# A new order for the LayerNorm stage, the merge gates through tanh, and earlier loads and halos in an eight-core decoder layer

## The diff under test

In the LayerNorm stage the squares, sums, gates and silus of the tiles are interleaved in another order, and the gates A of chunks 4 to 7 move one step later. Both merge gates are computed as tanh of half the argument; the multiplications add 1 to it, and the factor one half goes into the first residual gate. The halos of the width-31 convolution are written chunk by chunk, and the first two GLUs stand after the third and the fifth `rx` step. The first tile of x for the second half is loaded, squared and summed during `ffn` of the first half, and normed ahead of the last group of `down`. The samples' part of the norm is done by three VectorE instructions over all eight channel chunks in place of three per chunk. Some lines that only follow from this (the halved bias, the wait for the state's halo, a new address for CSB) are left out below.

```diff
-        for k in range(5):
+        for k in range(4):
             self.ada(8 + k)
             self.ada(k)
             self.nrm(0, 1, 0, k)
         self.sq(0, 1, 1)
         self.stat(0, 1, 1)
-        for k in range(5):
+        for k in range(4):
             self.nrm(0, 1, 1, k)
-        for k in range(5, 8):
+        for k in range(4, 8):
             self.ada(8 + k)
             self.ada(k)
             for t in range(2):
                 self.nrm(0, 1, t, k)
+        self.nrms(0, 1)
...
     def mix(self, p):
         nt = len(TILES[p])
...
                 if j + 1 < len(TILES[p - 1]):
                     self.sq(p - 1, 3, j + 1)
                 self.fin(p - 1, j)
-        self.step("conf0", p)
-        self.glu(p, 0)
-        self.bounce(p, 0, None)
-        self.glu(p, 1)
-        self.bounce(p, 1, None)
+            if j in (2, 4):
+                ch = j // 2 - 1
+                self.step("halo", p, ch)
+                self.glu(p, ch)
+                self.bounce(p, ch, None)
         self.mx(p, 0)
         for j in range(9):
+            if j < 2:
+                for ch in range(2 + 3 * j, 5 + 3 * j):
+                    self.step("halo", p, ch)
             self.rnn(p, j)
             if j < 8:
                 self.conv(p, j)
@@ -326,24 +344,27 @@
                 self.bounce(p, j + 2 if j < 6 else None, j)
             if 1 <= j <= 3:
                 self.rx(p, j + 6)
-            if j > 4:
-                self.mga(p, j - 1)
+            if j > 5:
+                self.mga(p, j - 2)
             adas(3)
         self.lnsq(p, 0)
         self.rnn(p, 9)
-        split = ([0, 1], [2, 3]) if nt == 2 else ([0], [1], [2, 3])
-        for t in range(nt):
-            if t > 0:
-                self.lnsq(p, t)
-            self.lnstat(p, t)
-            for f in split[t]:
-                self.mga(p, f)
-            for ch in range(8):
-                a = self.step("ln", p, ch, t)
-                a.stt = [self.nst - 2, self.nst - 1]
-                self.gt(a)
-            if t == 0:
-                self.step("scan", p, 9)
+        self.mga(p, 7)
+        self.lnstat(p, 0)
+        self.step("scan", p, 9)
+        self.lnsq(p, 1)
+        self.mga(p, 0)
+        self.lnstat(p, 1)
+        self.ln(p, 0)
+        self.mga(p, 1)
+        if nt == 3:
+            self.lnsq(p, 2)
+            self.lnstat(p, 2)
+        self.ln(p, 1)
+        self.mga(p, 2)
+        self.mga(p, 3)
+        if nt == 3:
+            self.ln(p, 2)
         self.step("xload", p)
         for f in range(8):
             self.proj("co", p, f, ("w_co", f))
...
                 self.stat(p, 2, nt - 1)
+                if p == 0:
+                    self.nrms(p, 2)
                 for ch in range(8):
                     self.nrm(p, 2, nt - 1, ch)
...
+            if p + 1 < NPASS and n == 17:
+                self.step("xn", p + 1, 0, 0)
+            if p + 1 < NPASS and n == 22:
+                self.sq(p + 1, 1, 0)
+            if p + 1 < NPASS and n == 23:
+                self.stat(p + 1, 1, 0)
         self.mul(p, 23)
         self.down(p, 1, 7)
         if p + 1 < NPASS:
             nn = len(TILES[p + 1])
-            for t in range(nn):
+            for t in range(1, nn):
                 self.step("xn", p + 1, 0, t)
+            for ch in range(8):
+                self.nrm(p + 1, 1, 0, ch)
             for f in range(8):
                 self.down(p, 2, f)
-                if f >= 1 and f - 1 < nn:
-                    self.sq(p + 1, 1, f - 1)
-                if f >= 2 and f - 2 < nn:
-                    self.stat(p + 1, 1, f - 2)
+                if f >= 4 and f - 3 < nn:
+                    self.sq(p + 1, 1, f - 3)
+                if f >= 5 and f - 4 < nn:
+                    self.stat(p + 1, 1, f - 4)
                     for ch in range(8):
-                        self.nrm(p + 1, 1, f - 2, ch)
+                        self.nrm(p + 1, 1, f - 4, ch)
             self.sq(p, 3, 0)
...
+    FS = alloc("FS", [128, 8, NS * TS], F32, at=rat + 20 * 2 * NCMAX)
     XN = [[alloc("XN00", [128, 8, 512], F32, at=yat), alloc("XN01", [128, 8, 512], F32, at=rat)],
-          [alloc("XN10", [128, 8, 384], F32, at=yat), alloc("XN11", [128, 8, 384], F32, at=rat),
-           alloc("XN12", [128, 8, 384], F32, at=rat + 12288)]]
+          [alloc("XN10", [128, 8, 384], F32, at=rat), alloc("XN11", [128, 8, 384], F32, at=rat + 12288),
+           alloc("XN12", [128, 8, 384], F32, at=yat)]]
...
-            return lambda k, tl: g.wait_ge(*C.at("H", p, which, k, tl.t))
+            def ready(k, tl):
+                g.wait_ge(*C.at("H", p, which, k, tl.t))
+                if tl.ns:
+                    g.wait_ge(*C.at("H s", p, which))
+            return ready
...
+                if i // 8 == 2:
+                    g.wait_ge(*C.at("HBA"))
+                    e.activation(out=MOD[:, i, :], in_=ps1(s.ps[0], 17), func=AF.Identity, bias=HBA[:, i - 16:i - 15], scale=0.5).then_inc(
+                        C.sems["act_mod"], C.up("act_mod", "bank free", s.ps[0]))
...
                     g.wait_ge(*C.at("mga", p, i, c.t))
-                    e.activation(out=c.of(YA[:, i, :]), in_=c.ps, func=AF.Sigmoid).then_inc(C.sems["act_merge"], C.up("act_merge", "gate a", p, i))
+                    e.activation(out=c.of(YA[:, i, :]), in_=c.ps, func=AF.Tanh, scale=0.5).then_inc(C.sems["act_merge"], C.up("act_merge", "gate a", p, i))
...
                     g.wait_ge(*C.at("mgb", p, i, tl.t))
-                    e.activation(out=GT[n % 4][:, 0:tl.cn], in_=ps1(b, tl.cn), func=AF.Sigmoid).then_inc(C.sems["act_merge"], C.up("act_merge", "bank free", b))
+                    e.activation(out=GT[n % 4][:, 0:tl.cn], in_=ps1(b, tl.cn), func=AF.Tanh, scale=0.5).then_inc(C.sems["act_merge"], C.up("act_merge", "bank free", b))
...
-                if tl.ns:
-                    o = tl.pn
-                    tbs = by_sample(tb[:, o:o + NS * TS])
-                    e.tensor_tensor(out=tb[:, o:o + NS * TS], in0=src[:, o:o + NS * TS], in1=rs[:, o:o + NS * TS], op=ALU.mult).then_inc(
-                        C.sems["dve_norm"], C.up("dve_norm", "normed", p, s.which, i))
-                    g.wait_ge(*C.at("normed", p, s.which, i))
-                    e.tensor_tensor(out=tbs, in0=tbs, in1=mod_s(sc, i), op=ALU.mult).then_inc(
-                        C.sems["dve_norm"], C.up("dve_norm", "scaled s", p, s.which, i))
-                    g.wait_ge(*C.at("scaled s", p, s.which, i))
-                    g.wait_ge(*C.at("mod", sh * 8 + i))
-                    e.tensor_tensor(out=by_sample(H[:, i, tl.c0 + o:tl.c0 + tl.cn]), in0=tbs, in1=mod_s(sh, i), op=ALU.add).then_inc(
-                        C.sems["dve_norm"], C.up("dve_norm", "H s", p, s.which, i))
                 e.scalar_tensor_tensor(out=tb[:, 0:tl.pn], in0=src[:, 0:tl.pn], scalar=mod_p(sc, i), in1=rs[:, 0:tl.pn], op0=ALU.mult, op1=ALU.mult).then_inc(
                     C.sems["dve_norm"], C.up("dve_norm", "scaled", p, s.which, i, s.t))
-                if i == 7:
+                if i == 7 and not tl.ns:
                     C.also(("scaled", p, s.which, i, s.t), "STAT read", n)
                     if s.which == 1:
                         C.also(("scaled", p, s.which, i, s.t), "nrm read", p, s.t)
+            elif kind == "nrms":
+                tl = TILES[p][1]
+                sc, sh = (1, 0) if s.which == 1 else (4, 3)
+                n = s.stt[0]
+                o = tl.pn
+                src = XN[p][1][:, :, o:tl.cn] if s.which == 1 else X[:, :, tl.c0 + o:tl.c0 + tl.cn]
+                g.wait_ge(*C.at("rstd", n))
+                if s.which == 2:
+                    g.wait_ge(*C.at("yb", p, 7, 1))
+                e.tensor_tensor(out=FS, in0=src, in1=STAT[n % 4][:, o:tl.cn].unsqueeze(1).to_broadcast([128, 8, NS * TS]), op=ALU.mult).then_inc(
+                    C.sems["dve_norm"], C.up("dve_norm", "normed", p, s.which))
+                g.wait_ge(*C.at("normed", p, s.which))
+                for ch in range(8):
+                    g.wait_ge(*C.at("mod scale", sc * 8 + ch))
+                    g.wait_ge(*C.at("mod", sh * 8 + ch))
+                fs = FS.rearrange("p c (s t) -> p c s t", t=TS)
+                e.tensor_tensor(out=fs, in0=fs, in1=MOD[:, sc * 8:sc * 8 + 8, 0:16].unsqueeze(3).to_broadcast([128, 8, NS, TS]), op=ALU.mult).then_inc(
+                    C.sems["dve_norm"], C.up("dve_norm", "scaled s", p, s.which))
+                g.wait_ge(*C.at("scaled s", p, s.which))
+                e.tensor_tensor(out=H[:, :, tl.c0 + o:tl.c0 + tl.cn].rearrange("p c (s t) -> p c s t", t=TS), in0=fs,
+                                in1=MOD[:, sh * 8:sh * 8 + 8, 0:16].unsqueeze(3).to_broadcast([128, 8, NS, TS]), op=ALU.add).then_inc(
+                    C.sems["dve_norm"], C.up("dve_norm", "H s", p, s.which))
+                C.also(("H s", p, s.which), "STAT read", n)
+                if s.which == 1:
+                    C.also(("H s", p, s.which), "nrm read", p, 1)
...
```

(55 more changed lines are left out.)

## What the kernel has to compute

```python
h = _rmsnorm(x, g_norm1) * (1 + scale1) + shift1            # shift, scale, gate from silu(c) @ w_ada + b_ada
z = h @ w_in    # [conf_v 1024 | conf_g 1024 | rnn_x 1280 | rnn_gate 1280 | mg_a 1024 | mg_b 1024]
u = conf_v * sigmoid(conf_g)
u = causal_dwconv(conf_buf, u, w_conf_dw)                   # width 31
u = silu(layernorm(u)); y_a = u @ w_conf_out
xr = causal_dwconv(rconv_buf, rnn_x, w_rnn_conv)            # width 4
r, ig = sigmoid(blockdiag(xr, w_rg)), sigmoid(blockdiag(xr, w_ig))
a = exp(-8 * r * softplus(-lru_lambda)); bx = sqrt(1 - a*a) * ig * xr
hs = linear_scan(a, bx, h0); y_b = (hs * gelu(rnn_gate)) @ w_rnn_out
x = x + gate1 * ((sigmoid(mg_a) * y_a + sigmoid(mg_b) * y_b) @ w_out)
h = _rmsnorm(x, g_norm2) * (1 + scale2) + shift2
up = causal_dwconv(ffn_buf, h @ w_up, w_ffn_dw)             # width 3, 6144 columns
g, v = split(up)
x = x + gate2 * ((gelu(g) * v) @ w_down); y = rmsnorm(x, g_final)
```

## Where the time went without the edit

| what | value |
|---|---|
| time, median of 3 runs | 1533.79 us (1529.72 to 1662.4) |
| the profiled execution, its own time | 1537.55 us |
| its span on the slowest core (core 1) | 1536.2 us |
| TensorE matmuls, busy | 1319.9 us (86%) |
| VectorE, busy | 987.1 us (64%) |
| ScalarE, busy | 857.9 us (56%) |
| GpSimd, busy | 473.2 us (31%) |
| mean granted TensorE clock of that core | 0.941 |

### Its profile

How to read it: one execution, slowest core, us unless ns; L and a number is a source line. 1 busy time by engine, 2 the same in 40 slices (tenths; PEclk the granted TensorE clock), 3 DMA queues, 4 the chain that set the end, 5 groups by cost and what they waited for, 6 DMA issues and landing times.

```text
span 1536.2 us, 22704 instructions; the slowest of 8 cores (1519.1 to 1536.2 us)
## 1 busy us (share of the span) xinstructions
PE 1319.9 (86%) x7500; PEld 702.6 (46%) x7500; DVE 987.1 (64%) x1208; ACT 857.9 (56%) x1197; POOL 473.2 (31%) x834
## 2 busy tenths in 40 slices
PE   1585998757999799999789898983999999999996
PEld 1233455322444244444245565541566556666663
DVE  1483665347665699888378466537566559776675
ACT  3544676695104676556383676898411487545543
POOL 3165364200111264443114443310011126423320
PEclk9997999887999899999899999986899999999998
DMA  9945977934544166544825644744244234454443
GB/s 198 193 60 107 158 126 148 167 63 128 87 78 76 22 110 98 80 71 78 190 40 139 121 95 94 146 73 137 39 68 78 42 55 72 68 76 62 69 90 124
DMA packets 109265, 150.63 MB, mean 98 GB/s; under 512 B 40560, under 2 KB 56176, under 8 KB 108864
## 3 DMA queue, kind: packets, MB, share of 16 engines
q0 software_dynamic: 58304, 99.05, 41.5%
q1 hardware_dynamic: 50848, 50.14, 11.5%
HBM read 225.18 MB, written 22.94 MB: 162 GB/s over the span
## 4 chain that ended last, share of the span: by engine, by line
PE 57%; DVE 11%; ACT 11%; DMA 8%; issue 7%; POOL 5%; DVEq 0%; ACTq 0%; SPq 0%; POOLq 0%
PE psb L655 54%; POOL UC L1275 3%; DMA WB<-w_in 2%; DMA WB<-w_ada 2%; DVE FT L1058 2%; DMA U<-u 2%; DMA XN<-xT 1%; PE psb L718 1%; DVE GT L1039 1%; DVE GT L1142 1%; ACT SQ L791 1%; PE psb L684 1%; DVE BR L1111 1%; ACT H L809 1%; ACT SQ L897 1%
## 5 line engine op out<-in xcount | busy, mean ns | idle before, releaser
L655 PE MATMUL psb<-H,WB 128*128 128x384 bf16 (+1 forms) x4000 | 782.9, 355 | 46.2 <-ACT H L809 28.1
L655 PEld LDWEIGHTS psb<-H,WB 128*128 128x128 bf16 x4000 | 395.1, 99 | 410.8 <-issue 93.3
L1183 DVE SCALAR_TENSOR_TENSOR FT<-UPB,PV,FT 128x896 f32<-128x896 bf16 (+2 forms) x288 | 274.4, 972 | 85.8 <-ACT FT L948 54.9
L946 ACT ACTIVATE UPB<-psb 128x128 bf16<-128x128 f32 (+5 forms) x175 | 117.9, 674 | 149.7 <-PE psb L655 149.0
L655 PE MATMUL psb<-GV,WB 128*128 128x384 bf16 (+1 forms) x960 | 184.6, 350 | 1.3 <-DVE GV L1190 1.3
L948 ACT ACTIVATE FT<-psb,PV 128x128 f32<-128x128 f32 (+5 forms) x175 | 149.9, 857 | 19.0 <-DVE GV L1190 19.0
L655 PEld LDWEIGHTS psb<-GV,WB 128*128 128x128 bf16 x960 | 94.3, 98 | 85.2 <-issue 4.6
L1275 POOL CAST UC<-FT 128x896 bf16<-128x896 f32 (+2 forms) x24 | 79.8, 3462 | 151.0 <-DVE FT L1067 151.0
L982 DVE SCALAR_TENSOR_TENSOR X<-psb,MOD,X 128x384 f32<-128x384 f32 (+4 forms) x113 | 90.5, 817 | 36.1 <-PE psb L655 35.8
L1219 POOL DMA_DIRECT2D WB<-w_in x104 | 56.5, 551 | 160.8 <-PE psb L655 134.9
L935 ACT ACTIVATE GT<-psb 128x384 f32<-128x384 f32 (+1 forms) x40 | 21.2, 533 | 150.0 <-PE psb L655 150.0
(11 more groups left out here) (130 smaller groups left out, 1633.8 us busy)
## 6 DMA issues: line engine op xcount, KB each, us to landing
WB<-w_in POOLq DMA_DIRECT2D x104, 256.0 KB, 7.3
WB<-w_up POOLq DMA_DIRECT2D x96, 256.0 KB, 4.3
WB<-w_ada POOLq DMA_DIRECT2D x48, 256.0 KB, 10.8
WB<-w_dn POOLq DMA_DIRECT2D x48, 256.0 KB, 4.9
WB<-w_ro POOLq DMA_DIRECT2D x32, 160.0 KB, 4.2
XN<-xT SPq DMA_DIRECT2D x3, 1536.0 KB, 22.2
X<-xT SPq DMA_DIRECT2D x1, 4608.0 KB, 17.1
yT<-X SPq DMA_DIRECT2D x3, 1536.0 KB, 5.9
```

The source lines that it names most:

```text
L655: mm = e.matmul(ps1(n, tl.cn), lhsT=wb(m)[:, k, :], rhs=rhs(x, tl), start=x == 0, stop=x == len(ks) - 1)
L946: e.activation(out=windows(UPB[:, s.sl, :], 2, c, 2), in_=c.ps, func=AF.Copy).then_inc(C.sems["act_up"], C.up("act_up", "UPB", p, i))
L1183: e.scalar_tensor_tensor(out=c.of(f), in0=windows(UPB[:, s.sl, :], 2, c, tap), scalar=pv("wfd", i * 3 + tap), in1=c.of(f), op0=ALU.mult, o ...
```

## A guess before measuring

TensorE was taken to bound the kernel in the merge and channel-mixing stages, the change acting at four seams where it stands still. Gains summed to 51 us, less 8, giving 1490 us, between 1466 and 1514.

## Measured

Faster: a run takes 1.0% less time than it did.

| what | before | after |
|---|---|---|
| time, median of 5 runs | 1535.23 us | 1517.83 us |
| ratio, with its 95% interval | | 0.9898 [0.9874, 0.9922] |
| span of the profiled execution, slowest core | 1536.2 us | 1516.3 us |
| VectorE busy | 987.1 us | 983.2 us |
| ScalarE busy | 857.9 us | 842.9 us |

The account below looks back on a forecast made before the run.

Parts of the forecast that it names:

- collisions: 8 us taken off for weight loads and ScalarE work that come to stand in the way once the convolution starts earlier.
- the first term of the sum: First convolution's wait for U8, up to 20.0 us: one halo ahead and the first GLU four steps earlier give 15 us.
- The LayerNorms: TensorE waits 41.9 us for squares; ScalarE remains the limit, only its waits and some table loads go: 8 us each half.
- The seam between the halves: TensorE's wait for squares of X, 10.0 us at longest, and most of a shorter one go, with some clock: 12 us.
- The samples' norm: Waits for H, 28.1 us, lie partly at this norm; long instructions in place of many short ones give 5 us.
- The convolution loop: Fewer table loads in the convolution loop add 3 us.

## Looking back

### Why the prediction was wrong

The prediction had the direction right, summed 51 us over five terms and took off 8 for collisions, which left 43. Measured were some 16. The step that failed is the first term of the sum, and no other missed by as much: 15 us at the first convolution, by writing one halo ahead of the first GLU in place of eight and by putting the first two GLUs among the rx steps.

**The first convolution (15 us forecast, about nothing measured).** The prediction read the wait of 20.0 us for U8 (the convolution's input), saw GpSimd's halos and two DMAs on the chain, and took them away. That much happened: U8 is there in time. But the convolution needs two operands, and the prediction did not ask when the second, the masked taps, would be ready. VectorE builds them behind all seven rx convolutions, and each GLU put among these leaves VectorE idle for some 7 us, since a later rx waits until GpSimd has copied the GLU's output. So the taps came at 125.69 us in place of 109.82 (2 to 3 us of this are the later start), and TensorE waited 15.6 us for them in the first half and 8.0 in the second, where the old waits for U8 were 20.0 and 5.2 us:

```profile
PE psb L755 <- DVE MX L1138: 8.0, 1, 8.0
```

(waits of TensorE, 765 to 845 us, after). With the halos and GLUs undone and all else kept the kernel took 1519.09 us, ratio 0.9909 [0.9892, 0.9927] to the kernel before, against 1517.83 us and 0.9898 with them: the part was worth nothing. With the taps alone moved ahead of the last two rx convolutions it took 1504.09 us, ratio 0.9824 [0.9807, 0.9841]. Against the kernel without the part that is 13 us, most of the 15 us of the term, which had been there to get. With the halos still spread but the GLUs put back behind the last rx it took 1508.5 us, ratio 0.9837 [0.9791, 0.9883]: the halos alone gained some 11 us, and the early GLUs, as they were placed, lost some 9 of them. This is the main cause of the outcome: what the halos gained went into a new wait for the taps, which the early GLUs held back in VectorE's order. Even with the taps ahead, the first convolution of the first half waited 6.7 us more, for a bank of PSUM that the last rx held until GpSimd's copy of the second GLU was done. VectorE's list is worked in order in this trace (the taps depend on no rx product, and still come last, at 125.69 us; moved ahead in the list they came at 106.32). The Trainium skill says in "PSUM — Partial Sum Buffer", section "Engine vs sequencer instructions", that the queues of ScalarE, VectorE and GpSimdE are strict FIFO; the trace agrees.

**The LayerNorms (16 us forecast, 7.8 measured).** The mechanism was right, the size was off by half: 8 us were expected in each half. TensorE's wait for the squares fell from 41.9 to 16.9 us (7.4 of the 25 us came back as waits for the silus), but ScalarE paces the stage, as the prediction said, and the stage's length, from the first square to the last silu, fell only from 56.7 to 55.6 us in the first half and from 73.4 to 66.7 in the second. With the sigmoids put back (new order kept) the stages took 57.1 and 72.1 us; with the old order put back (tanh kept) 53.9 and 70.7. So most of the gain is the gates' table loads: tanh alone gains 5.5 us, the order alone 0.9, and both together 7.8. In the first half the order costs 1.7 us. There, 16 silus now stand nearly in a row and are paced by VectorE's two instructions for each: they take 20.1 us from the first to the last, and 16.6 us in two groups with the old order. ScalarE's timeline after:

```profile
353.38 0.81 ACT L960 ACTIVATE UC<-GT,PV 128x512 bf16<-128x512 f32 x1 [0.65 <-DVE GT L1202]
354.83 0.81 ACT L960 ACTIVATE UC<-GT,PV 128x512 bf16<-128x512 f32 x1 [0.65 <-DVE GT L1202]
356.29 0.81 ACT L960 ACTIVATE UC<-GT,PV 128x512 bf16<-128x512 f32 x1 [0.65 <-DVE GT L1202]
357.01 1.00 ACT L969 ACTIVATE YA<-psb 128x1024 bf16<-128x1024 f32 x1
357.91 0.80 ACT L960 ACTIVATE UC<-GT,PV 128x512 bf16<-128x512 f32 x1
```

A silu of 0.81 us starts every 1.46 us; and between silu, tanh and silu (L960, L969, L960) no table load stands; with the sigmoids put back two stand there. Over the whole span the loads went from 94 to 83 per core (96 with the sigmoids put back, 81 with the old order put back: tanh saves 13, the order adds 2). "ScalarE: Activation LUTs" of the Trainium skill, section "What ACT_TABLE_LOAD costs", gives about 1283 ns for one; the trace agrees, 1283 ns on the mean. The busy times of the second half's LayerNorm, from its first square to its last silu, before and then after (stretch, length, busy of PE, PEld, DVE, ACT and POOL, then the granted clock, DMA share and GB/s):

```profile
1019.50:1092.90 73.40, 39.50 (x175) 18.41 (x175) 41.61 (x64) 59.97 (x82) 3.16 (x6) 0.71 0.30 84
1008.20:1075.00 66.80, 44.31 (x199) 21.26 (x199) 41.51 (x64) 56.88 (x81) 3.69 (x7) 0.78 0.36 97
```

ScalarE stays the busiest engine, for 82% of the stage before and 85% after, which fits the prediction's reading that it paces the stage. Its work fell by 3.1 us and its idle time by another 3.5. TensorE was busy for 39.50 us before and for 44.31 after, at a granted clock of 0.71 and 0.78.

**The seam between the halves (12 us forecast, 9.9 measured).** Right in mechanism and nearly in size. TensorE's waits for the squares of x at this seam, 690 to 790 us, went from 13.3 to 0.3 us (before, then after):

```profile
PE psb L684 <- ACT SQ L791: 13.3, 2, 10.0
PE psb L721 <- ACT SQ L828: 0.3, 1, 0.3
```

The early tile is normed at once. ScalarE still stands idle for the load of the other two tiles, which begins only after the last GV product. Its timeline after:

```profile
732.60 4.32 ACT L846 ACTIVATE H<-GT,MOD 128x384 bf16<-128x384 f32 x8 [3.71 <-DVE GT L1070]
745.14 3.41 ACT L828 ACTIVATE SQ<-XN 128x384 bf16<-128x384 f32 x8 [8.21 <-DMA XN<-xT]
754.16 3.41 ACT L828 ACTIVATE SQ<-XN 128x384 bf16<-128x384 f32 x8 [5.61 <-DMA XN<-xT]
```

**The samples' norm (5 us forecast, 4.1 measured).** Right in size: the stage from the first `up` eviction to the last GV product shortened from 237.6 to 233.5 us, and TensorE's waits for H between 470 and 535 us went from 13.8 to 9.7 us. No run undid the seam's part or this one alone, so that each stage's gain comes from its part is argued.

**The convolution loop (3 us forecast, a loss of 2.7 measured) and the start (not forecast, a loss of 3.0).** The loops were 161.1 and 145.9 us long and became 163.2 and 146.5. TensorE's waits for weights between 60 and 300 us rose from 18.0 to 23.6 us, which can be the reason; it is not shown. At the start, x's second tile now waits until the first has landed. Before, the two landed 18.9 and 36.9 us after their issue near 1 us; after, the first still takes 18.49 us and the second lands near 44.7 us. Chain of waits, after:

```profile
1.05 18.49 DMA XN<-xT
19.61 25.07 DMA XN<-xT
```

So the serial load made the first tile hardly earlier and the second some 6 us later (it landed at 35.5 to 38.7 us before and at 42.6 to 44.8 after, over the eight cores). TensorE's waits for the squares of x in the first 60 us grew with it, before and then after:

```profile
PE psb L684 <- ACT SQ L791: 6.7, 2, 4.9
PE psb L721 <- ACT SQ L828: 21.3, 2, 15.3
```

That this is what the 3.0 us at the start come from is argued from these rows; no run undid it alone, and the order of the norms changed there too.

### What to carry to other kernels

Before a wait is counted as gain, write down when every other operand of the waiting instruction will be ready in the new order: the wait falls only to the next of them, here from 20.0 us for U8 to 15.6 us for the taps. A step that is put earlier in a list which every engine works in order pushes back all that stands behind it, so move the small producers (here two instructions of 1.5 us, worth some 11 to 14 us) ahead along with it. Try the parts of a change one by one: here the spread halos gained some 11 us and the early GLUs lost some 9, and the two together looked like nothing. And where one engine paces a stage, only its own work counts: look there for table loads and for the engine that feeds it.

### What the runs showed of the hardware that was not expected

With x's two tiles issued together, the first landed 18.9 us after its issue; with the second held back until it had landed, 18.49 us after. Over the eight cores the first landed at 17.3 to 20.0 us and at 17.4 to 19.5 us. The second tile, 2 MB alike, took 25.07 us with no other load of x in flight. In these runs holding the second load back did not make the first one faster, while other loads (the modulation slabs) ran beside both.
